# Five adaLN groups moved into the latent's feed-forward, ScalarE's squares one unit later, a norm spread over five units

## The chip, the cores and the metric

The kernel runs on 8 cores of one Trainium2 chip, two dies of four cores (0 to 3 and 4 to 7). All cores run the same program, each on its own share of the tokens. The metric is the device time of the slowest core, in microseconds. The engines' short names are PE (TensorE), DVE (VectorE), ACT (ScalarE), SP (SyncE, which here issues the transfers); PEld is TensorE's weight load.

## What is computed

Two layers of a diffusion backbone over latent tokens (1024) and context tokens (256), model width 1024, feed-forward width 2816. Layer 0 mixes tokens by a Conformer convolution, layer 1 by windowed attention with grouped queries, in which the latent also reads the context's keys. Cut to what matters:

```python
for i in range(DEPTH):                                  # 2 layers
    sh1, sc1, g1, sh2, sc2, g2 = adaln_params(c, ada_w[i], ada_b[i])      # silu(c) @ w + b, split in six
    a = rms_norm(h, norm_g[i, 0]) * (1.0 + sc1) + sh1
    ac = rms_norm(hc, norm_g[i, 0]) * (1.0 + csc1) + csh1                 # the same with c_ctx
    y, yc = conformer_conv(a), conformer_conv(ac)       # layer 0; layer 1: windowed_gqa(a, ac)
    h = h + g1 * rms_norm(y, norm_g[i, 1])
    f = conv_ffn(rms_norm(h, norm_g[i, 2]) * (1.0 + sc2) + sh2)
    h = h + g2 * rms_norm(f, norm_g[i, 3])
    # and hc in the same way, in layer 0

def conv_ffn(h, w_up, conv_w, conv_b, w_down):
    z = depthwise_conv(h @ w_up, conv_w, conv_b)        # three taps
    gate, val = jnp.split(z, 2, axis=-1)
    return (jax.nn.silu(gate) * val) @ w_down
```

## The kernel before

Each core holds 128 latent tokens with a halo, 388 columns in the first layer, and all 256 context tokens. Activations lie with the model width on the partitions, as 8 tiles (KT = 8) of 128 channels.

**Units.** The weights are streamed as 254 units of 512 KB or a little less. A unit has up to 8 k-tiles of 128x128, and TensorE makes one output tile from it. SP's queue loads units into a ring of three (`raw`, 3 slots). For the units of layer 0 and of the projections for keys, ScalarE makes the high part of the weights (`w_hi`, L642) and VectorE the rest (`w_lo`, L1025), two units ahead of the product, into three slots. TensorE then makes three products per k-tile: high by high, low by high, high by low (L1544; L1574 and L1582 for a pair of units made at once). Such a unit is 24 matmuls with 8 k-tiles, 21 with 7. Other units ("plain") are used as loaded.

The order of units is written out in `plan()`: 0 to 15 the convolution's gated input, 16 to 23 its output product for the latent, 24 to 39 the first up-projections of the latent's feed-forward (two units per gate tile), 40 to 47 its first down-projection, which uses the products of the gate (the ring `z_hi`, `z_lo`) of the tiles before it, 48 to 61 more up-projections, 62 to 69 the second part of the down-projection, and so on; 74 to 81 the convolution's output for the context, 102 to 115 up-projections of the context and 116 to 123 its first down-projection; 168 to 179 the projections for queries, keys and values (12 units, t = 0 to 11; the keys are t = 8 and 9), 180 to 187 the attention's output product, and 188 to 253 the second layer's feed-forward. In an up-projection ScalarE evicts the product with the middle tap (L863), VectorE adds the other taps (L1331, L1334), ScalarE applies SiLU (L869) or makes the high part of the product, VectorE multiplies (L1340) and makes the low part (L1344).

**Modulation groups.** The adaLN product is cut into 48 groups of 1 MB of weights. A group is loaded by SP (`ada_slot`, three slots, from `adastream`, 8 KB in one piece per partition), TensorE makes 16 fp32 matmuls from it (`ada`, L1638) into a bank, ScalarE copies the row out (`row_out`, L656), TensorE turns the row onto partitions (`turn`, 4 matmuls, L1645), and VectorE makes the shift, scale and gate from some groups at a time (`modulation`). `ADA_BEFORE_LOAD` names the unit's load ahead of which a group's transfer stands in SP's queue. The last five groups, 43 to 47, serve layer 1 alone. Their transfers stand ahead of the load of unit 27, their products on TensorE between the sums of the norm ahead of the latent's feed-forward (`pre_sum(joins[0])`) and the first pair of up-projection units, and their row copies on ScalarE here:

```python
            join_piece(joins[0], PRE_INV)
            for g in range(ADA_JOIN + 3, N_MOD):
                row_out(g)
            join_piece(joins[0], LOW, range(KT))
```

**Joins.** The norm, gate and residual between two sub-layers is a join, cut in five kinds of pieces: POST_INV and POST (the norm of the sub-layer's output and the update of the stream h; L1134, L1073 on VectorE, the square for the next norm's sum on ScalarE, L688), PRE_INV, PRE and LOW (the next norm: VectorE scales, L1081, ScalarE makes the high part, L674, VectorE the low part of the input `a_both`, L1090). `joins[0]` is the latent's between mixer and feed-forward, `joins[2]` the latent's between its feed-forward and layer 1, `joins[3]` the context's there. `pieces_at()` places the pieces at units; at that unit ScalarE and VectorE do their share in `beside(u)`. Join 2 has one POST tile at each of units 116 to 123. Join 3 has its PRE of all eight tiles and the first four LOW at the query unit t = 2, the other LOW at t = 3.

**Tile T** holds 8 tiles of 645 columns and is used for the convolution's output, squares and scaled inputs; the latent has its first 388 columns. ScalarE's and VectorE's instruction order is the program's order, so a waiting instruction holds all behind it.

Of the kernel before, what the change touches and what calls it, by code (L numbers as in the profile page):

```python
# [16 lines left out]
F32 = mybir.dt.float32  # L17
# [57 lines left out]
ADA_CONV = ADA_FIRST + ADA_IN_GLU  # L75
ADA_NORM = ADA_CONV + 6
ADA_JOIN = ADA_NORM + 2
CONV_WAIT = {0: 3, KT - 1: 3}
ADA_AT_START = 4
FIRST_UNITS = 2  # L80
# [87 lines left out]
def pieces_at():  # L168

    at = {}  # L170

    def place(j, u, kind, tiles=()):
        at.setdefault(u, []).append((j, kind, tiles))

    first = CM_C + KT
    place(1, first + 1, POST_INV)
    for m, tiles in enumerate(((0, 1, 2), (3, 4, 5), (6, 7))):
        place(1, first + 1 + m, POST, tiles)
    place(1, first + 5, PRE_INV)
    for m, tiles in enumerate(((0, 1), (2, 3, 4), (5, 6, 7))):  # L180
        place(1, first + 5 + m, PRE, tiles)
    for m in range(4):
        place(1, first + 6 + m, LOW, (2 * m, 2 * m + 1))
    place(2, C_UP + 2, POST_INV)
    first = down_unit(0, 0, 1)["u"]
    for k in range(KT):
        place(2, first + k, POST, (k,))
    place(2, first + KT + 3, PRE_INV)
    first = down_unit(1, 0, 1)["u"]
    for k in range(KT):  # L190
        place(2, first + k, PRE, (k,))
        place(2, first + k + 1, LOW, (k,))
    first = AT["qkv"]
    place(3, first, POST_INV)
    place(3, first, POST, range(KT))
    place(3, first + 2, PRE_INV)
    place(3, first + 2, PRE, range(KT))
    place(3, first + 2, LOW, range(4))
    place(3, first + 3, LOW, range(4, KT))
    return at  # L200


PIECES_AT = pieces_at()
POST_SUM_AT = {CM_C + KT: 1, C_UP: 2, AT["qkv"]: 3}
PRE_SUM_AT = {CM_C + KT + 4: 1, down_unit(0, 0, 1)["u"] + KT + 1: 2, AT["qkv"] + 2: 3}
CONV_ITEMS = KT * ((CW + 1) // 2)
# [2 lines left out]
def conv_items_at(u):  # L209

    if AT["cm"] <= u < AT["cm"] + KT:
# [3 lines left out]

LN_SQUARES_AT = {CM_C - 9 + i: (2 * i, 2 * i + 1) for i in range(4)}
LN_SUMS_AT = CM_C - 6
ADA_BEFORE_LOAD = {n + 2 * KT: gs for n, gs in {3: range(ADA_CONV, ADA_JOIN), 6: range(ADA_JOIN, ADA_JOIN + 3),
                                             11: range(ADA_JOIN + 3, N_MOD)}.items()}
WARMING = 6  # L220


# [36 lines left out]
def ada_plan():  # L259

    used, plan = {}, []
    for g in range(N_MOD):
        if g < ADA_AT_START:
            s = ADA_SLOTS + g
        else:
            s = (g - ADA_AT_START) % ADA_SLOTS
        before = used.setdefault(s, [])
        plan.append((s, len(before) + 1, before[-1] if before else None))
        before.append(g)
    return plan  # L270
# [21 lines left out]
def backbone(nc, xg, xh, wstream, adastream, vec, consts, bconsts, edges, rope, out):  # L292
    with ExitStack() as ctx:
# [65 lines left out]
        lin = [sb(f"lin{j}", [P, G], F32, rC + 2720 * (4 + j)) for j in range(2)]  # L359
        gate = [sb(f"gate{j}", [P, G], F32, rC + 2720 * (6 + j)) for j in range(2)]  # L360
        ada_row = sb("ada_row", [P, 2, 2 * P], F32, rC + 2720 * 8)
        silu_c = sb("silu_c", [P, KT, 32], F32, rC + 2720 * 8 + 2048)
        assert rC + 2720 * 8 + 3072 <= rR + qs_at + 2 * NQ * NQT * 4 and 4 * G <= 2720
        z1_hi = sb("z1_hi", [P, FT, OWN], F32R, rR)
        z1_lo = sb("z1_lo", [P, FT, OWN], F32R, rR + FT * OWN * 4)
        assert 2 * FT * OWN * 4 <= Z_RING * ZN * 8
# [20 lines left out]
        bcst = sb("bcst", [P, 3 * P + W_LAT], BF16, take((3 * P + W_LAT) * 2))  # L387
        edge = sb("edge", [P, 64], F32, take(256))
        mod = [sb(f"mod{l}", [P, 2, 48], F32, take(384)) for l in range(2)]
        eps_t = sb("eps_t", [P, 1], F32, take(4))  # L390
        warm = sb("warm", [P, 8], F32, take(32))
        soft = sb("soft", [P, 5, 17], F32, take(5 * 17 * 4))
# [15 lines left out]
        loaded0 = [sem(f"loaded0_{j}") for j in range(RAW)]  # L408
        loaded1 = [sem(f"loaded1_{j}") for j in range(DEEP)]
        ada_loaded = [sem(f"ada_loaded{j}") for j in range(ADA_SLOTS)]  # L410
        ada_came = [sem(f"ada_came{j}") for j in range(ADA_AT_START)]
        hi_ready, lo_ready = sem("hi_ready"), sem("lo_ready")
        unit_done, out_act = sem("unit_done"), sem("out_act")
# [73 lines left out]
        def ada_at(g):  # L487

            s, times, before = ADA_PLAN[g]
            if s < ADA_SLOTS:  # L490
                return ada_slot[s], ada_loaded[s], times, before
            return ada_early[s - ADA_SLOTS], ada_came[s - ADA_SLOTS], times, before

        def edge_tile(n):

            return 4 if n % 2 == 0 else 0

        def row_bank(g):

            return 5 + g % 2  # L500
# [45 lines left out]
        def _(sp):  # L546
# [19 lines left out]
            def ada(g):  # L566
                to, came, _, before = ada_at(g)
                if before is not None:
                    sp.wait_ge(ada_used, before + 1)
                sp.dma_start(to[:], adastream[g]).then_inc(came, 16)  # L570

            sp.dma_start(cst[:], consts).then_inc(ones_loaded, 16)
# [58 lines left out]
        def _(act):  # L631
# [20 lines left out]
            def row_out(g):  # L652
                act.wait_ge(ada_used, g + 1)
                if g > 1:
                    act.wait_ge(ada_turned, g - 1)
                A(ada_row[:, g % 2], PS[:, row_bank(g), 0:2 * P], ACT.Copy).then_inc(row_ready, 1)  # L656

            def warm_roots(n):

# [40 lines left out]

            def beside(u):

                for j, kind, tiles in PIECES_AT.get(u, ()):
                    join_piece(joins[j], kind, tiles)

            act.wait_ge(zeros_set, 1)
# [113 lines left out]
            join_piece(joins[0], POST, range(KT))  # L820
            ahead(AT["up0"])
            join_piece(joins[0], PRE_INV)
            for g in range(ADA_JOIN + 3, N_MOD):
                row_out(g)
            join_piece(joins[0], LOW, range(KT))


# [21 lines left out]
            for x in UNITS[AT["up0"]:AT["qkv"]]:  # L849
                u, part = x["u"], x["part"]  # L850
                ahead(u)
                ctx_norm(u)
                beside(u)
                n_z = Z_AT[part][1] - Z_AT[part][0]
                if x["name"] == "cm":
                    cm_out(x)
                elif x["name"] == "up0":
                    e, f, j, b = x["e"], x["f"], x["j"], x["bank"]
                    if e >= 2:
                        act.wait_ge(zl_done if j else prod_done, e - 1)  # L860
                    act.wait_ge(unit_done, u + 1)
                    tap = 4 * (f + FT * j)
                    A((cv if j else cg)[e % 2][:, 0:n_z], PS[:, b, 1:1 + n_z], ACT.Identity, scale=col("cw0", tap + 1),  # L863
                      bias=col("cw0", tap + 3)).then_inc(centre_tap, 1)
                    if j == 0:
                        if e:
                            zh(e - 1)
                        act.wait_ge(gate_tap, 2 * e + 2)
                        A(cg[e % 2][:, 0:n_z], cg[e % 2][:, 0:n_z], ACT.Silu).then_inc(silu_done, 1)  # L869
                else:  # L870
                    n, yn = x["n"], ys[part][:, x["n"]]
                    if x["g"] == 0:
                        act.wait_ge(unit_done, u + 1)
                        A(yn[:, 1:1 + n_z], PS[:, x["bank"], 0:n_z], ACT.Copy).then_inc(out_act, 1)
                    if x["g"] == LAST:
                        if n == 0:
                            if part:
                                zh(NPASS - 1)
                            warm_roots(3)
                        lo, hi = PARTS[part]  # L880
                        act.wait_ge(y_added, x["added"])
                        A(T[:, n, lo:hi], yn, ACT.Square).then_inc(squared_out, 1)
# [133 lines left out]
        def _(dve):  # L1016
# [357 lines left out]
            for x in UNITS[AT["up0"]:AT["qkv"]]:  # L1374
# [3 lines left out]
                if u == CM_C + KT:  # L1378
                    running_sum(joins[1], KT - 1)
                elif u == C_UP:  # L1380
                    running_sum(joins[2], KT - 1)
                elif u == AT["up0"] + 2:
                    modulation(1, 0, 48, N_MOD, 2 * KT + 2)
                beside(u)
                conv_ctx(conv_items_at(u) - (1 if x["name"] == "up0" and conv_items_at(u) else 0))
# [140 lines left out]
        def _(pe):  # L1526
# [103 lines left out]
            def ada(g):  # L1630

                weights, came, times, _ = ada_at(g)
                pe.wait_ge(came, 16 * times)
                if g >= ADA_FIRST + 2:
                    turn(g - 2)
                for k in range(KT):
                    c = 32 * (k % 4)
                    last = MM(PS[c:c + 32, row_bank(g), 0:2 * P], silu_c[:, k, :], weights[:, k, :], start=(k < 4), stop=(k >= 4),  # L1638
                              tile_position=(0, c))
                last.then_inc(ada_used, 1)  # L1640

            def turn(g):
                pe.wait_ge(row_ready, g + 1)
                for r, (l, f) in enumerate(ada_tiles(g)):
                    last = MM(sums_of_tile(g)[:, 2 * P * l + 2 * f:2 * P * l + 2 * f + 2], ada_row[:, g % 2, r * P:(r + 1) * P], vec_sb[:, VEC["pick"][0]:VEC["pick"][0] + 2],  # L1645
                              start=True, stop=True)
                last.then_inc(ada_turned, 1)

# [90 lines left out]
            ada(ADA_JOIN + 1)  # L1739
            ada(ADA_JOIN + 2)  # L1740
            pre_sum(joins[0])
            for g in range(ADA_JOIN + 3, N_MOD):
                ada(g)
            turn(N_MOD - 2)
            turn(N_MOD - 1)
            masked_tile = lambda k: pe.wait_ge(masked, k + 1)
            pair(UNITS[AT["up0"]:AT["up0"] + 2], lambda k: a_hi[:, k], lambda k: a_lo[:, k], wide[0], (masked_tile, masked_tile))
            for x in UNITS[AT["up0"] + 2:AT["qkv"]]:
# [12 lines left out]
                beside(x["u"])  # L1761
                if x["u"] == LN_SUMS_AT:
                    ln_sums(1)

            def after(t):

# [277 lines left out]
```

## Time and profile before

| what | us |
|---|---|
| median of 3 runs (1182.1 to 1198.29) | 1182.91 |
| the profiled execution's own time | 1182.1 |
| its span, on core 4, the slowest | 1180.2 |
| shortest span of a core (core 6) | 1153.9 |
| TensorE busy on core 4 | 1081.9 (92%) |
| VectorE busy | 852.0 (72%) |
| ScalarE busy | 532.1 (45%) |

The span runs from a core's first to its last instruction. Busy shares are means over stages with different limits, so what a wait costs is read in its own stage. In a timeline the brackets hold an engine's idle time before the instruction and the instruction that ended it; the chain of waits is followed back from the last instruction, at each step to what released it. The granted clock is the share of TensorE's full 2.4 GHz that the chip gave.

### The profile page before, as it was taken

The page shows a single profiled execution, that of the slowest core. Times are in us where ns is not written, and L with a number is a line of the kernel's source. Part 1 is how long each engine was busy: PE and PEld are TensorE (multiplying, and loading weights), DVE is VectorE, ACT ScalarE, POOL GpSimd, SP SyncE. Part 2 cuts the span into 40 slices and gives each one's busy share as a digit, 9 for nine tenths or more (in the row PEclk, how much of TensorE's full clock was granted, in tenths as well). Part 3 has the DMA queues.
Part 4 walks back from the last instruction along what each step waited for, and adds up shares of the span by engine and source line. Part 5 has one row for each costly group of instructions (what it writes and reads, how often), then busy time and mean ns, then how long its engine had stood idle before and what let it go on. Part 6 is the DMA issues. An engine that isn't in the chain of part 4 may idle for free.

```text
span 1180.2 us, 18341 instructions; the slowest of 8 cores (1153.9 to 1180.2 us)
## 1 busy us (share of the span) xinstructions
PE 1081.9 (92%) x7186; PEld 988.0 (84%) x7186; DVE 852.0 (72%) x1653; ACT 532.1 (45%) x963; POOL 15.5 (1%) x27
## 2 busy tenths in 40 slices
PE   6999999889899999899999998899987978889997
PEld 4688887487699999898988998789986866789996
DVE  2799999889688998878577577589867644155554
ACT  4332222264344344427565464466554465244444
POOL 0000000000000000000000000000000012000000
PEclk9899999777788899998999999999999999868887
DMA  9777877784233343332523344446453250657860
GB/s 290 244 214 225 258 232 213 229 272 157 111 93 105 109 141 107 96 120 90 177 72 127 126 146 141 141 139 200 164 160 109 84 178 1 206 166 266 266 239 18
DMA packets 46100, 189.77 MB, mean 161 GB/s; under 512 B 5184, under 2 KB 6464, under 8 KB 39744
## 3 DMA queue, kind: packets, MB, share of 16 engines
q1 hardware_dynamic: 46016, 188.62, 49.5%
q8 instruction: 57, 0.93, 0.3%
q14 instruction: 27, 0.22, 0.1%
HBM read 188.07 MB, written 0.52 MB: 160 GB/s over the span
## 4 chain that ended last, share of the span: by engine, by line
PE 54%; DVE 28%; ACT 10%; issue 3%; DMA 3%; SPq 0%; ACTq 0%; DVEq 0%
PE PS L1544 28%; PE PS L1601 10%; DVE w_lo L1025 9%; ACT w_hi L642 4%; PE PS L1638 4%; PE PS L1611 2%; DMA ada_slot<-adastream 2%; DVE even_c L1251 2%; DVE odd_c L1251 2%; PE PS L1910 2%; DVE inv L1034 2%; DVE cg L1334 2%; DVE cv L1334 2%; DVE cg L1331 1%; DVE cv L1340 1%
## 5 line engine op out<-in xcount | busy, mean ns | idle before, releaser
L1544 PE MATMUL PS<-a_both,w_hi 128*128 128x258 f32 (+1 forms) x1728 | 401.2, 322 | 17.9 <-DVE w_lo L1025 13.8
L1544 PEld LDWEIGHTS PS<-a_both,w_hi 128*128 128x128 f32 x1728 | 303.7, 197 | 28.5 <-DVE w_lo L1025 23.7
L1025 DVE TENSOR_TENSOR w_lo<-raw,w_hi 128x1024 fp32r<-128x1024 f32 (+1 forms) x194 | 232.4, 1199 | 90.7 <-ACT w_hi L642 90.4
L1544 PE MATMUL PS<-a_both,w_lo 128*128 128x258 f32 (+1 forms) x864 | 270.0, 318 | 0.0
L642 ACT ACTIVATE w_hi<-raw 128x1024 fp32r<-128x1024 f32 (+1 forms) x194 | 199.6, 1030 | 19.8 <-PE PS L1544 15.4
L1544 PEld LDWEIGHTS PS<-a_both,w_lo 128*128 128x128 f32 x864 | 169.4, 197 | 0.4
L1544 PE MATMUL PS<-z_hi,w_hi 128*128 128x386 f32 (+1 forms) x352 | 111.8, 320 | 10.3 <-DVE w_lo L1025 7.6
L1544 PE MATMUL PS<-z_hi,w_lo 128*128 128x386 f32 (+1 forms) x352 | 109.7, 314 | 0.0
L1601 PEld LDWEIGHTS PS<-n,raw 128*128 128x128 f32 x704 | 99.6, 227 | 4.7 <-issue 3.0
L1544 PE MATMUL PS<-z_lo,w_hi 128*128 128x386 f32 (+1 forms) x352 | 103.0, 314 | 0.4 <-DVE z_lo L1344 0.4
L1601 PE MATMUL PS<-n,raw 128*128 128x130 f32 x704 | 99.8, 312 | 2.7 <-DVE n L1099 2.7
L1544 PEld LDWEIGHTS PS<-z_hi,w_hi 128*128 128x128 f32 x352 | 68.0, 193 | 14.1 <-DVE w_lo L1025 11.2
L1225 DVE SCALAR_TENSOR_TENSOR even<-zp_l,vec_sb,even 128x388 f32<-128x388 f32 x120 | 73.9, 616 | 0.0
L1225 DVE SCALAR_TENSOR_TENSOR odd<-zp_l,vec_sb,odd 128x388 f32<-128x388 f32 x112 | 69.0, 616 | 0.0
L1544 PEld LDWEIGHTS PS<-z_hi,w_lo 128*128 128x128 f32 x352 | 67.9, 193 | 0.0
L1544 PEld LDWEIGHTS PS<-z_lo,w_hi 128*128 128x128 f32 x352 | 65.9, 193 | 0.6 <-DVE z_lo L1344 0.6
L869 ACT ACTIVATE cg<-cg 128x386 f32<-128x386 f32 (+1 forms) x44 | 20.8, 473 | 85.5 <-DVE cg L1334 85.5
L1251 DVE SCALAR_TENSOR_TENSOR even_c<-zp_c,vec_sb,even_c 128x256 f32<-128x256 f32 x120 | 57.4, 478 | 0.1
L1544 PE MATMUL PS<-g_hi,w_hi 128*128 128x338 f32 x224 | 54.7, 325 | 0.7 <-ACT lin L748 0.7
L1645 PEld LDWEIGHTS PS<-vec_sb,ada_row 128*128 128x128 f32 x192 | 28.9, 212 | 30.5 <-DMA ada_slot<-adastream 15.1
L1251 DVE SCALAR_TENSOR_TENSOR odd_c<-zp_c,vec_sb,odd_c 128x256 f32<-128x256 f32 x112 | 53.5, 477 | 0.0
L1638 PE MATMUL PS<-ada_slot,silu_c 128*32 128x256 f32 x704 | 53.1, 424 | 0.0
(257 smaller groups left out, 1568.3 us busy)
## 6 DMA issues: line engine op xcount, KB each, us to landing
raw<-wstream SPq DMA_DIRECT2D x222, 512.0 KB, 4.4
ada_slot<-adastream SPq DMA_DIRECT2D x44, 1024.0 KB, 8.1
raw<-wstream SPq DMA_DIRECT2D x32, 448.0 KB, 3.4
ada_early<-adastream SPq DMA_DIRECT2D x4, 1024.0 KB, 19.4
xin<-xg SPq DMA_DIRECT2D x4, 676.0 KB, 9.7
h<-xh SPq DMA_DIRECT2D x1, 2584.0 KB, 16.3
out<-y SPq DMA_DIRECT2D x4, 128.0 KB, 2.0
vec_sb<-vec SPq DMA_DIRECT2D x1, 421.5 KB, 12.4
```

What stands on the lines that cost most here:

```text
L642: A(parts_of(u)[0][:, 0:nt], raw[:, 0:nt], ACT.Copy).then_inc(hi_ready, 1)
L1025: TT(lo[:, 0:nt], raw[:, 0:nt], hi[:, 0:nt].bitcast(F32), ALU.subtract).then_inc(lo_ready, 1)
L1034: last = nc.vector.reciprocal(inv[:, lo:hi], tot[:, lo:hi])
L1225: STT(acc[:], src, tap, acc[:], ALU.mult, ALU.add).then_inc(done, 1)
L1251: STT(acc[:], src, tap, acc[:], ALU.mult, ALU.add).then_inc(done, 1)
L1334: STT(dst, PS[:, b, 2:2 + n_z], col("cw0", tap + 2), dst, ALU.mult, ALU.add).then_inc(done, 1)
L1544: last = MM(PS[:, b + i, 0:n], w[:, k, :], mv(k)[:, c:c + n], start=start, stop=stop)
L1601: last = MM(PS[:, x["bank"] + i, 0:n], raw[:, k], moving(k)[:, c:c + n], start=(k == 0), stop=(k == nt - 1))
L1611: last = MM(PS[:, bank + i, 0:w // parts], ones, tile(k)[:, i * (w // parts):(i + 1) * (w // parts)], start=(k == 0), stop=(k == n - 1))
L1638: last = MM(PS[c:c + 32, row_bank(g), 0:2 * P], silu_c[:, k, :], weights[:, k, :], start=(k < 4), stop=(k >= 4), tile_position=(0, c))
L1645: last = MM(sums_of_tile(g)[:, 2 * P * l + 2 * f:2 * P * l + 2 * f + 2], ada_row[:, g % 2, r * P:(r + 1) * P], vec_sb[:, VEC["pick"][0]:VE ...
L1910: MM(PS[:, 4 + half, :], z1_hi[:, f], w[:, 4 * half:4 * half + 4], start=(f == 0 and w is w_high), stop=False)
```

## The change

Three things are changed. (1) The five late groups, 43 to 47 (`ADA_LATE` = 43), are loaded into the first 256 columns of the tile T, in rows of 1 KB, one at a time: the first when the eight inputs of the up-projection are finished (`masked`), each other when the one before is used. Their transfers stand ahead of the loads of units 31, 38, 45, 52 and 59, their products on TensorE behind units 30, 37, 44, 51 and 58, their row copies on ScalarE in the unit after that, behind the split, and their turns on TensorE behind that unit. The rows lie in columns 256 to 383 of T. VectorE's modulation step from them moves from unit 26 to unit 61. The silu of the condition gets space of its own. (2) ScalarE's squares of join 2 are made one unit after VectorE's update of the tile. (3) Join 3 scales two tiles in each of the query units t = 3 to 6, and makes two low parts in each of t = 4 to 7.

```diff
+ADA_LATE = ADA_JOIN + 3
+LATE_EVERY = 7
...
-    place(3, first + 2, PRE, range(KT))
-    place(3, first + 2, LOW, range(4))
-    place(3, first + 3, LOW, range(4, KT))
+    for m in range(4):
+        place(3, first + 3 + m, PRE, (2 * m, 2 * m + 1))
+        place(3, first + 4 + m, LOW, (2 * m, 2 * m + 1))
...
+def squares_behind(u):
+
+    here = [piece for piece in PIECES_AT.get(u, ()) if piece[0:2] != (2, POST)]
+    return [piece for piece in PIECES_AT.get(u - 1, ()) if piece[0:2] == (2, POST)] + here
...
+LATE_AT = {AT["up0"] + 6 + LATE_EVERY * i: ADA_LATE + i for i in range(N_MOD - ADA_LATE)}
 ADA_BEFORE_LOAD = {n + 2 * KT: gs for n, gs in {3: range(ADA_CONV, ADA_JOIN), 6: range(ADA_JOIN, ADA_JOIN + 3),
-                                             11: range(ADA_JOIN + 3, N_MOD)}.items()}
+                                             }.items()}
+ADA_BEFORE_LOAD.update({u + 1: (g,) for u, g in LATE_AT.items()})
...
+        if g >= ADA_LATE:
+            plan.append((None, g - ADA_LATE + 1, g - 1 if g > ADA_LATE else None))
+            continue
...
-        silu_c = sb("silu_c", [P, KT, 32], F32, rC + 2720 * 8 + 2048)
+        silu_c = sb("silu_c", [P, KT, 32], F32, take(KT * 32 * 4))
...
+            if s is None:
+                return T[:, :, 0:2 * P], ada_late, times, before
...
+        def row_at(g):
+
+            if g < ADA_LATE:
+                return ada_row[:, g % 2].rearrange("p (a b) -> p a b", b=P)
+            return T[:, 2 * (g % 2):2 * (g % 2) + 2, 2 * P:3 * P]
...
                 if before is not None:
                     sp.wait_ge(ada_used, before + 1)
+                elif g == ADA_LATE:
+
+                    sp.wait_ge(masked, KT)
                 sp.dma_start(to[:], adastream[g]).then_inc(came, 16)
...
-                A(ada_row[:, g % 2], PS[:, row_bank(g), 0:2 * P], ACT.Copy).then_inc(row_ready, 1)
+                A(row_at(g), PS[:, row_bank(g), 0:2 * P].rearrange("p (a b) -> p a b", b=P), ACT.Copy).then_inc(row_ready, 1)
...
-                for j, kind, tiles in PIECES_AT.get(u, ()):
+                for j, kind, tiles in squares_behind(u):
...
             join_piece(joins[0], PRE_INV)
-            for g in range(ADA_JOIN + 3, N_MOD):
-                row_out(g)
             join_piece(joins[0], LOW, range(KT))
...
                 ahead(u)
+                if u - 1 in LATE_AT:
+                    row_out(LATE_AT[u - 1])
...
-                elif u == AT["up0"] + 2:
+                elif u == max(LATE_AT) + 3:
                     modulation(1, 0, 48, N_MOD, 2 * KT + 2)
...
-                if g >= ADA_FIRST + 2:
+                if ADA_FIRST + 2 <= g < ADA_LATE:
                     turn(g - 2)
...
             pre_sum(joins[0])
-            for g in range(ADA_JOIN + 3, N_MOD):
-                ada(g)
-            turn(N_MOD - 2)
-            turn(N_MOD - 1)
+            turn(ADA_LATE - 2)
+            turn(ADA_LATE - 1)
...
+                if x["u"] in LATE_AT:
+                    ada(LATE_AT[x["u"]])
+                elif x["u"] - 1 in LATE_AT:
+                    turn(LATE_AT[x["u"] - 1])
```

## Rows read from the trace of the kernel before

**Rows 1.** Cores, the span from the first to the last instruction, mean granted clock.
```profile
core 1: 1179.5 us, clock 0.937
core 2: 1160.7 us, clock 0.958
...
core 4: 1180.2 us, clock 0.915
```

**Rows 2.** Core 4, two stretches: busy time and instructions by engine, clock, DMA share.
```profile
327.00:430.00 103.00, 101.33 (x511) 98.36 (x510) 92.56 (x185) 43.30 (x64) 0.00 (x0) 0.85 0.34 108
1046.00:1180.00 134.00, 127.47 (x818) 120.07 (x816) 69.80 (x165) 58.98 (x119) 0.00 (x0) 0.80 0.61 204
```

**Rows 3.** Chain of waits, core 4, 280 to 360: start, duration, what.
```profile
302.75 7.73 DMA ada_slot<-adastream
...
313.75 0.62 ACT a_both L674
...
350.99 1.23 DVE w_lo L1025
...
359.76 1.05 ACT w_hi L642
```

**Rows 4.** Timeline of VectorE, 280 to 345; idle before in brackets.
```profile
302.54 1.69 DVE L1081 SCALAR_TENSOR_TENSOR T<-h,mod,inv 128x388 f32<-128x388 f32 x3
314.39 0.62 DVE L1090 SCALAR_TENSOR_TENSOR a_both<-T,mod,a_both 128x388 fp32r<-128x388 f32 x1 [10.16 <-ACT a_both L674]
```

**Rows 5.** Core 1, the first of those stretches.
```profile
327.00:430.00 103.00, 94.34 (x514) 89.73 (x513) 92.31 (x185) 43.63 (x64) 0.00 (x0) 1.00 0.36 110
```

**Rows 6.** Chain of waits, core 4, 716 to 790.
```profile
731.13 1.09 DVE w_lo L1025
732.73 0.63 DVE h L1073
734.18 0.85 ACT w_hi L642
735.06 1.09 DVE w_lo L1025
...
752.41 3.16 PE PS L1544 x24
```

**Rows 7.** Chain of waits, core 4, 885 to 960.
```profile
906.41 3.25 DVE T L1081 x8
909.66 1.59 DVE a_both L1090 x4
...
923.77 8.79 PE PS L1544 x48
```

**Rows 8.** Timeline of VectorE, 884 to 942.
```profile
917.12 0.29 DVE L1424 TENSOR_TENSOR cg<-rb,rope_sb 128x130 f32<-128x130 f32 x1 [0.34 <-ACT rb L920]
917.66 0.29 DVE L1426 TENSOR_TENSOR cv<-PS,rope_sb 128x130 f32<-128x130 f32 x1 [0.25 <-PE PS L1781]
...
922.49 1.23 DVE L1025 TENSOR_TENSOR w_lo<-raw,w_hi 128x1024 fp32r<-128x1024 f32 x1
```

**Rows 9.** Timeline of TensorE, 280 to 345.
```profile
285.68 0.58 PE L1645 MATMUL PS<-vec_sb,ada_row 128*128 128x2 f32 x4
286.19 1.26 PE L1638 MATMUL PS<-ada_slot,silu_c 128*32 128x256 f32 x16
```

**Rows 10.** Chain of waits over the whole span, a later stretch.
```profile
801.84 29.43 PE PS L1544 x243
```

**Rows 11.** Timeline of TensorE, 726 to 729.
```profile
728.34 0.39 PE L1544 MATMUL PS<-z_hi,w_hi 128*128 128x256 f32 x1 [1.06 <-DVE w_lo L1025]
```

**Rows 12.** Timeline of ScalarE, 280 to 345.
```profile
313.47 0.38 ACT L656 ACTIVATE ada_row<-PS 128x256 f32<-128x256 f32 x1 [3.06 <-PE PS L1638]
```

**Rows 13.** DMA issues: count, KB each, median us from issue to landing.
```profile
raw<-wstream SPq DMA_DIRECT2D x222, 512.0 KB, 4.4
ada_slot<-adastream SPq DMA_DIRECT2D x44, 1024.0 KB, 8.1
```

More of the change, by code:

```diff
@@ L217 @@
 LN_SUMS_AT = CM_C - 6
+LATE_AT = {AT["up0"] + 6 + LATE_EVERY * i: ADA_LATE + i for i in range(N_MOD - ADA_LATE)}
 ADA_BEFORE_LOAD = {n + 2 * KT: gs for n, gs in {3: range(ADA_CONV, ADA_JOIN), 6: range(ADA_JOIN, ADA_JOIN + 3),
-                                             11: range(ADA_JOIN + 3, N_MOD)}.items()}
+                                             }.items()}
+ADA_BEFORE_LOAD.update({u + 1: (g,) for u, g in LATE_AT.items()})
+assert max(LATE_AT) + 3 < LN_SUMS_AT
 WARMING = 6
@@ L361, in backbone @@
         ada_row = sb("ada_row", [P, 2, 2 * P], F32, rC + 2720 * 8)
-        silu_c = sb("silu_c", [P, KT, 32], F32, rC + 2720 * 8 + 2048)
-        assert rC + 2720 * 8 + 3072 <= rR + qs_at + 2 * NQ * NQT * 4 and 4 * G <= 2720
+        assert rC + 2720 * 8 + 2048 <= rR + qs_at + 2 * NQ * NQT * 4 and 4 * G <= 2720
         z1_hi = sb("z1_hi", [P, FT, OWN], F32R, rR)
@@ L410, in backbone @@
         ada_loaded = [sem(f"ada_loaded{j}") for j in range(ADA_SLOTS)]
+        ada_late = sem("ada_late")
         ada_came = [sem(f"ada_came{j}") for j in range(ADA_AT_START)]
@@ L1644, in turn @@
                 for r, (l, f) in enumerate(ada_tiles(g)):
-                    last = MM(sums_of_tile(g)[:, 2 * P * l + 2 * f:2 * P * l + 2 * f + 2], ada_row[:, g % 2, r * P:(r + 1) * P], vec_sb[:, VEC["pick"][0]:VEC["pick"][0] + 2],
+                    last = MM(sums_of_tile(g)[:, 2 * P * l + 2 * f:2 * P * l + 2 * f + 2], row_at(g)[:, r], vec_sb[:, VEC["pick"][0]:VEC["pick"][0] + 2],
                               start=True, stop=True)
```

## The prediction

> **What bounds the kernel now.** I read the list of cores first [rows 1]. The slowest, core 4, has a span of 1180.2 us; its execution took 1182.1 us, so 1.9 us lie outside the span. The median of the runs is 0.8 us higher, so a sum made against 1182.1 hardly shifts for it. Cores 1 and 4 end some 19 us behind core 2. On core 4 TensorE is granted 0.80 of its 2.4 GHz in the last 134 us [rows 2]; nothing of the change lies there. What counts is how much earlier the slow cores reach that stretch. I then read the chain of waits over the four stretches that the change touches.
>
> Stretch A, the seam between the convolution mixer and its feed-forward: the chain lies 7.73 us on a transfer of modulation weights, and comes back through ScalarE's high part of the feed-forward's input at 313.75 [rows 3]. VectorE shows the gap: three input tiles are scaled at 302.54, then 10.16 us idle until the first low part at 314.39 [rows 4].
>
> Stretch B, the latent's feed-forward behind it. On core 4 TensorE is busy 101.33 of 103 us at a clock of 0.85 [rows 2]: it sets the pace. On core 1, at full clock, it is busy 94.34 [rows 5], and the weight splits and gate arithmetic set the pace.
>
> Stretch C, units 118 to 125, the context's first down-projection. The chain repeats one round, w_lo, h, w_hi, w_lo, 3.93 us long [rows 6]. In the code ScalarE squares the tile that VectorE has just updated (h) before it makes the next w_hi, so each split waits for the update, and TensorE for the split.
>
> Stretch D, the context's norm in the query units. VectorE scales eight tiles in a row and makes the low parts [rows 7], and the split of the first keys' unit comes only at 922.49 [rows 8].
>
> **The change, part by part.**
>
> *A, the late groups leave the seam.* On ScalarE the five row copies no longer stand ahead of the high parts, so the first high part waits for nothing but tile 0's scaling. It takes 0.62 us [rows 3] and lies beside the scaling of tiles 1 and 2, which ends at 302.54 + 1.69 = 304.23 [rows 4]. The first low part then starts there and not at 314.39: all 10.16 us of idle go. TensorE's five groups leave too (products 1.26, a turn 0.58 each [rows 9]), and it is left waiting for the low part. Ends: 8.5, if the first pair of units starts cold and runs on longer, and 11. I take **−10.2**; next late is VectorE's own scaling.
>
> *C, squares one unit later.* ScalarE squares the tile of the unit before, which is ready, so w_hi no longer waits for h. The round falls back to what each engine needs. TensorE: 243 of these matmuls, in a later stretch without stalls, took 29.43 us, 0.1211 each [rows 10]. Units 119 to 125 have 153 (five units of 21, two of 24): 18.53 us. Now they run from 728.34, with 1.06 idle ahead [rows 11], to 752.41 + 3.16 = 755.57 [rows 6]: 28.29 us. Next late is TensorE, at 21 × 0.1211 = 2.54 us a unit; VectorE has w_lo 1.09, h 0.63 and a normalising product, less than 2.54 [rows 6]. If VectorE's waits on ScalarE add 0.5 us in seven units, 6.3 of the gain is left; that is the weak end, 10 the strong one. I take 28.29 − 18.53, **−9.8**.
>
> *D, the context's norm over five query units.* Eight scaled tiles took 3.25 us, four low parts 1.59 [rows 7]. Ahead of the first keys' split VectorE will have done six and four in place of eight and eight, 2 × 0.41 + 4 × 0.40 = 2.4 us less. Two query units in which it idled 0.34 + 0.25 us each [rows 8] now hold work: 1.2 us. The keys' first parts, 48 matmuls in 8.79 us [rows 7], are paced by that split and the next one, which gains less. Ends: 1.5 (one split's share) and 4.4 (half of the 8.79). I take **−3.5**, nearly all of 3.6.
>
> *B, what the late groups cost where they go.* TensorE has 1.26 + 0.58 = 1.84 us for each [rows 9], after units 30, 37, 44, 51 and 58. Up to unit 48, the first down-projection that needs new gate products, there are three: 5.5. On top comes a wait: the turn stands behind one more unit, and the row's copy stands on ScalarE behind the split of the unit after. Unit 31 starts when its split is done, 350.99 + 1.23 = 352.22 [rows 3], and takes 24 × 101.33/511 = 4.8 [rows 2], the group's products end at 352.2 + 4.8 + 1.3 = 358.3, but the split on ScalarE, at 359.76, takes 1.05 [rows 3] and the copy 0.38 [rows 12]: 361.2. So TensorE waits 2.9 us there; later turns find TensorE already behind, and wait less. Core 4's idle time in B hides 103 − 101.33 = 1.7 [rows 2]. Sum: 5.5 + 2.9 − 1.7 = **+6.7**. On core 1 the idle time is 8.7 [rows 5], more than 5.5 + 2.9, and I leave 0.7 there for what falls where no idle time is. Ends: 0.5, and 5 × 1.84 + 2.9 − 1.7 = 10.4 if all five count. Groups 46 and 47 I cost at nothing, since behind unit 48 TensorE again waits for gate products; without that cover they cost 2 × 1.84.
>
> *What else moves.* VectorE's modulation step goes from unit 26 to unit 61, the same few small instructions: nothing, in either place beside TensorE's units. Each 1 MB transfer takes 8.1 us from issue to landing, a unit's weights 4.4 [rows 13]. The five now stand one at a time ahead of a unit's load in SP's queue, past a wait on the group before, which by then is long used. A load is issued up to three units ahead, 3 × 4.8 = 14.4 us, and 8.1 + 4.4 = 12.5 fits. Rows of 1 KB in place of 8 KB: no transfer of that shape is in the trace; the low end is nothing, taken because the DMA engines are busy 0.34 in B [rows 2], the high end is in the slower rival. The first transfer's wait, for eight masked inputs, is over before the load of unit 31 is due.
>
> On the clock: core 4 has 0.85 over B and core 1 1.00 [rows 2, 5]. The Trainium skill, "TensorE: Matmul & The Clock Gate", Part 1, tells of a peak-current limiter that holds a whole die at 13/16 of the clock once three of its cores run dense matmuls. By that rule the denser stretches would slow core 1 too, and its figure would become core 4's sum; the trace bears out a clock near that figure, but not for every core at once.
>
> **The sum**, on core 4: 1182.1 − 10.2 − 9.8 − 3.5 + 6.7 = **1165.3**; I say 1165.
>
> **Rivals.**
>
> *Full clock in B.* If core 4 keeps the clock that core 1 has there, the late groups hide in TensorE's idle time. From core 1's span: 1179.5 + 1.9 − 23.5 + 0.7 = **1158.6**. For it: core 1's own row. Against: core 4's, with the same program, and work that only gets denser.
>
> *Every turn waits.* If ScalarE's copy holds TensorE for 2.9 us at each of three groups up to unit 48, and not at the first alone, B costs 5.5 + 8.7 − 1.7 = 12.5: **1171**. For it: the copy stands behind a split each time. Against: the lag of the first leaves later rows early.
>
> *The stall stays.* If something else than the row copies held the first high part, A gives nothing: **1175**. For it: the chain names only the last wait. Against: tile 0 was scaled by 304 and no other operand is missing.
>
> *Slower.* The transfers in 1 KB rows hold SP's queue, so that the weight loads behind them land late. The cover is 14.4 − 4.4 = 10.0 us; a transfer that takes 10.0 or less costs nothing, each us beyond counts five times, and from 10.0 + 16.8/5 = 13.4 us on the change is a loss. At 20 us: 5 × 10 − 16.8 = 33 lost, **1215**. Against: that is two and a half times the 8.1 of now.
>
> *Clock up at the end.* Core 2 ends 19 us ahead [rows 1]. If the slow cores get its clock behind an earlier start: 1165 − 19 = **1146**.
>
> **How the numbers follow.** Forecast 0.50, full clock in B 0.30, every turn waits 0.08, stall stays 0.03, clock up 0.05, slower 0.04. The range, 1155 to 1171, takes in the forecast's ends in the main, full clock with an error of 3, and the turns; it leaves out 0.05 + 0.04 + 0.03 and some 0.07 of tails. A measurement of this kernel tells about 2% from no change, so faster means under 1159.3: clock up, about 0.19 of the full-clock case, which stands on the border, and 0.10 of the forecast's strong ends: 0.34. Slower by over 2%: 0.04. Within: 0.62.
>
> **What would show each step.** A: VectorE's gap ahead of the first low part under 1 us. C: rounds near 2.6 us, TensorE without gaps. D: the first keys' split 3.5 us nearer to the start of the query units. B: one wait of about 3 us at the first late turn, small ones later; unit 48 some 6.7 us later against unit 24 on core 4. I am wrong if weights in B land late, if the clock of a late core in B or in the last 134 us is another, or if ScalarE's row copies hold the gate arithmetic behind them.

## Result, and the profile after

The changed kernel takes **1175.39 us** (median of 21 runs, 1164.86 to 1185.96) against 1183.57 in 21 runs of the kernel before: a ratio of **0.9916, 95% interval 0.9893 to 0.9939**. The forecast was 1165, 1155 to 1171. Ratios, counts and pairs of cores below take in only executions without one die well behind the other, and where before and changed kernel met low clocks in different executions, pairs of cores with the same clock are compared in place of the ratio.

The profiled execution is the shortest of the 21, 1164.86 us, and not among the 16 that the ratio takes in, so it shows the steps and not the median. Its list of cores:

```profile
core 1: 1160.1 us, clock 0.933
core 2: 1145.0 us, clock 0.950
...
core 4: 1163.0 us, clock 0.915
```

Core 4 has the clock that it had before [rows 1], and is 17.2 us shorter: the 17 of the sum. That agreement is partly luck, as the table at the end of this section shows.

The seam. VectorE's timeline answers to [rows 4]: no idle time stands ahead of the first low part any more, where there were 10.16 us.

```profile
297.93 1.69 DVE L1107 SCALAR_TENSOR_TENSOR T<-h,mod,inv 128x388 f32<-128x388 f32 x3
299.53 0.62 DVE L1116 SCALAR_TENSOR_TENSOR a_both<-T,mod,a_both 128x388 fp32r<-128x388 f32 x1
```

The late groups. TensorE's timeline: the first group's products, then its turn, which waits 2.70 us for ScalarE's copy of the row. The last group's turn, at 479.57, waits again, 4.07; the three between don't wait. Core 1, at full clock, waits longer at the first, 4.33 us, and is granted 0.50 from 350 to 354.

```profile
337.27 1.26 PE L1664 MATMUL PS<-T,silu_c 128*32 128x256 f32 x16
346.23 0.69 PE L1671 MATMUL PS<-vec_sb,T 128*128 128x2 f32 x4 [2.70 <-ACT T L682]
470.00 1.07 PE L1664 MATMUL PS<-T,silu_c 128*32 128x256 f32 x16
479.57 0.61 PE L1671 MATMUL PS<-vec_sb,T 128*128 128x2 f32 x4 [4.07 <-ACT T L682]
```

What the copy itself waits for stands on ScalarE's timeline. The split ahead of it comes behind the gate's SiLU, which idles 3.25 us for VectorE's taps; at 477.78, ahead of the last turn, it is the same 3.25 us.

```profile
344.43 0.53 ACT L895 ACTIVATE cg<-cg 128x386 f32<-128x386 f32 x1 [3.25 <-DVE cg L1360]
344.86 1.04 ACT L668 ACTIVATE w_hi<-raw 128x1024 fp32r<-128x1024 f32 x1
345.81 0.36 ACT L682 ACTIVATE T<-PS 128x256 f32<-128x256 f32 x1
```

The squares. The chain's round of w_lo, h and w_hi [rows 6] is gone; from unit 117 on it is one run of TensorE, 0.1215 us a matmul:

```profile
715.79 1.10 DVE w_lo L1051
...
716.94 23.70 PE PS L1570 x195
740.64 5.21 PE PS L1637 x16
```

The norm. The chain from 890 on answers to [rows 7]: pairs of tiles between the query units, the first keys' split at 903.84, and the keys' first part bound by the second split only:

```profile
893.75 0.88 DVE T L1107 x2
896.60 0.88 DVE a_both L1116 x2
...
903.84 1.23 DVE w_lo L1051
...
908.60 1.24 DVE w_lo L1051
909.88 4.51 PE PS L1570 x24
914.61 5.79 PE PS L1570 x48
```

The transfers in 1 KB rows land sooner than the others, 7.2 us, and from 330 to 480 no engine of cores 1 and 4 waits for a transfer:

```profile
ada_slot<-adastream SPq DMA_DIRECT2D x39, 1024.0 KB, 8.5
...
T<-adastream SPq DMA_DIRECT2D x5, 1024.0 KB, 7.2
```

The end of a unit's last matmul in the two profiled executions, on core 4 and on core 1, which has the full clock in the feed-forward apart from the waits (changed minus before, us, negative is earlier; a step is the difference of two such numbers):

| up to unit | core 4 | step | core 1 | step |
|---|---|---|---|---|
| 23, ahead of the seam | −4.6 | | +0.1 | |
| 24, behind the seam | −13.8 | A −9.2 | −10.4 | A −10.5 |
| 48, first down-projection past | −6.9 | B +6.9 | −8.4 | B +2.0 |
| 118, context's feed-forward | −5.0 | B +1.9 | −5.6 | B +2.8 |
| 125 | −14.9 | C −9.9 | −15.5 | C −9.9 |
| 167, ahead of the queries | −14.7 | | −16.2 | |
| 177 | −18.2 | D −3.5 | −19.7 | D −3.5 |
| 253 | −17.3 | +0.9 | −19.2 | +0.5 |

On core 4 the 4.6 us up to unit 23 aren't counted as the change's: it touches nothing ahead of unit 23, and core 1 moved by 0.1 there. Without them core 4's steps sum to −12.7, so the 17.2 was luck by 4.6 us.

### The profile page after: what moved, and what is told of

It reads as the page before. It is cut to its first block, busy times and chain, and to the rows that moved or that the text cites. A ratio compares the mean times of both kernels' runs of the same rounds, so it can differ in the third digit from the quotient of the medians.

```text
span 1163.0 us, 18338 instructions; the slowest of 8 cores (1135.2 to 1163.0 us)
## 1 busy us (share of the span) xinstructions
PE 1073.2 (92%) x7186; PEld 987.5 (85%) x7186; DVE 852.6 (73%) x1653; ACT 533.2 (46%) x963; POOL 15.5 (1%) x27
## 4 chain that ended last, share of the span: by engine, by line
PE 59%; DVE 26%; ACT 9%; issue 3%; DMA 3%; SPq 0%; DVEq 0%; ACTq 0%
PE PS L1570 32%; PE PS L1627 10%; DVE w_lo L1051 7%; ACT w_hi L668 4%; PE PS L1664 3%; PE PS L1637 2%; DVE inv L1060 2%; PE PS L1938 2%; DVE odd_c L1277 2%; DVE even_c L1277 2%; PE PS L1733 1%; DVE cg L1360 1%; PE PS L1671 1%; DMA ada_slot<-adastream 1%; PE PS L1608 1%
## 5 line engine op out<-in xcount | busy, mean ns | idle before, releaser
L1570 PE MATMUL PS<-z_hi,w_hi 128*128 128x386 f32 (+1 forms) x352 | 110.8, 318 | 2.8 <-ACT z_hi L859 2.5
L1570 PE MATMUL PS<-z_lo,w_hi 128*128 128x386 f32 (+1 forms) x352 | 103.1, 315 | 0.4 <-DVE z_lo L1370 0.4
L1570 PE MATMUL PS<-g_hi,w_lo 128*128 128x338 f32 x224 | 53.0, 318 | 0.0
L889 ACT ACTIVATE cg<-PS,vec_sb 128x386 f32<-128x386 f32 (+1 forms) x44 | 27.0, 615 | 52.6 <-PE PS L1570 46.6
## 6 DMA issues: line engine op xcount, KB each, us to landing
h<-xh SPq DMA_DIRECT2D x1, 2584.0 KB, 16.2
```

Of the source, the lines that this page charges most:

```text
L1570: last = MM(PS[:, b + i, 0:n], w[:, k, :], mv(k)[:, c:c + n], start=start, stop=stop)
```

## Experiments

Two theories from the start. **Clock:** the steps are worth what the table says, and the rest is taken by a lower granted clock on some cores. **Waits:** the rest is lost in the late groups' own waits, which differ from run to run at one clock. A third, called cover theory in the later expectations, was added after the first experiments: what a core loses at a low clock ahead of the seam was hidden before by the wait there, and what it loses behind it by TensorE's idle time. The 21 runs list the spans and clocks of all cores, alike in neighbours (0 and 1, 2 and 3, ...). The experiments fell on several chips: on five all cores normally stand at 0.955, on others pairs are lower, as on the one of the prediction.

**The changed kernel again, and one part at a time** on one chip. Edits: `late_only` is the changed kernel with

```diff
-    for m in range(4):
-        place(3, first + 3 + m, PRE, (2 * m, 2 * m + 1))
-        place(3, first + 4 + m, LOW, (2 * m, 2 * m + 1))
+    place(3, first + 2, PRE, range(KT))
+    place(3, first + 2, LOW, range(4))
+    place(3, first + 3, LOW, range(4, KT))
...
-                for j, kind, tiles in squares_behind(u):
+                for j, kind, tiles in PIECES_AT.get(u, ()):
```

and the other two are the kernel before with one of these in reverse: `norm_only` the first, `squares_only` the second (with the function `squares_behind`).

> The changed kernel unaltered, to see a second profile of it. Clock theory: of the runs, those with a slowest core near 0.915 of the full clock end near 1165 us (the 17 us of the sum), those with one near 0.89 near 1175; a profile of the second kind shows two neighbouring cores at about 0.81 in one more stretch than core 4 had before (which were two, 251 to 411 and the last 134 us), and the same unit times elsewhere. Waits theory: the runs differ in the waits of the late groups between units 30 and 60 by some 10 us at one and the same clock.

> Only the five late groups are moved; squares and norm as before. By steps at an equal clock: seam -10, feed-forward +5 to +9, so 1 to 5 us under before. Clock theory: the runs spread as far as those of the whole change if the seam's 10 us of idle on all cores was what kept a stretch of the clock up, and do not if it was the wait in the squares. Waits theory: the spread of the whole change, 20 us, is all here, and is seen in units 30 to 60.

> Only ScalarE's squares one unit later. At an equal clock 9.8 us under before: 1173.5. Clock theory: if the denser stretch lowers the clock of a pair of cores in the context's feed-forward behind 730 us, half or more of that is given back and the runs spread by 10 us or more. Waits theory: the full 9.8 with the narrow spread of before.

> Only the context's norm spread over five query units. At an equal clock 3.5 us under before: 1180. Clock theory and waits theory both: no change of the clock from so short a stretch, spread as before (about 3 us without the odd run).

Before 1166.36 here, all cores near 0.955.

| kernel | median us | ratio, 95% interval | saved |
|---|---|---|---|
| all three parts | 1147.38 | 0.9841 (0.9828 to 0.9854) | 19.0 |
| late groups | 1160.51 | 0.9945 (0.9931 to 0.9958) | 5.9 |
| squares | 1156.62 | 0.9925 (0.9912 to 0.9938) | 9.7 |
| norm | 1162.62 | 0.9969 (0.9960 to 0.9979) | 3.7 |

The parts sum to 19.3, the whole is 19.0, and the whole spreads by only 1.4 us. The waits theory falls: the same instructions with the same waits keep 19 us here. Squares and norm are as forecast. The late groups are 3.6 us short of the 9.5 (10.2 less 0.7) that the working gives for full clock. The saved column goes by medians of all executions; by the ratio their part is 6.4 and 3.1 short.

**No late groups, and turns one unit later** on another chip at 0.955. `no_late` is the kernel before with squares and norm changed; `turn_later` is the changed kernel with

```diff
-                elif u == max(LATE_AT) + 3:
+                elif u == max(LATE_AT) + 4:
...
-                elif x["u"] - 1 in LATE_AT:
-                    turn(LATE_AT[x["u"] - 1])
+                elif x["u"] - 2 in LATE_AT:
+                    turn(LATE_AT[x["u"] - 2])
```

> The changed kernel once more, beside the two that follow. Clock theory: where the slowest cores of before stand at 0.955 of the clock, as in the first four experiments, the change is worth 19 us (1166 to 1147); where they stand near 0.915, as in the runs of the prediction, it is worth 17 at the same clock, but its own slowest cores are often at 0.89 and it keeps only about 8. Waits theory is already against the four: the parts, -5.9, -9.7 and -3.7, add up to the whole there.

> Squares and norm as changed, the five late groups back at the seam. Without loss of clock 13.4 us under before (9.7 + 3.7). If the seam's idle time is what keeps the clock up where it is low at all, this kernel keeps its full gain there and its slowest cores do not fall under 0.91; if the denser context's feed-forward lowers the clock, they do.

> The changed kernel with each late group's turn on TensorE one unit later. In the changed kernel TensorE waited 2.7 to 4.3 us for a row copy at unit 32 and about 4 at unit 60, and not at the other three. Both waits should go: 3 to 8 us under the changed kernel where TensorE then has nothing else to wait for; no change if the gate products or the splits come no earlier for it.

Before 1166.29; the changed kernel 1149.04, 0.9849 (0.9832 to 0.9866); without late groups 1153.03, 0.9886 (0.9865 to 0.9907), 13.3 us and so the 13.4 of the two parts; **turns later 1145.28, 0.9812 (0.9795 to 0.9830)**, 3.8 us under the changed kernel; in its trace no turn waits more than 0.2 us for a row. What the wait at unit 60 cost is seen in windows of core 5: the changed kernel of the first experiment from 470 to 490 and 478 to 486 (us, then busy time and instructions of TensorE, its weight loads, VectorE, ScalarE, GpSimd, clock, DMA share, GB/s):

```profile
470.00:490.00 20.00, 15.95 (x73) 15.63 (x73) 15.51 (x30) 6.18 (x11) 0.00 (x0) 0.83 0.29 93
478.00:486.00 8.00, 7.66 (x27) 7.66 (x28) 6.62 (x12) 1.69 (x4) 0.00 (x0) 0.57 0.35 109
```

and the kernel with the turns later:

```profile
470.00:490.00 20.00, 18.43 (x104) 17.77 (x103) 17.61 (x35) 8.50 (x14) 0.00 (x0) 1.00 0.36 97
```

73 matmuls in place of 104. The pause of 4.05 us isn't all: behind it the clock is 0.57 over 8 us in which TensorE is busy for 7.66, near the lower of the two levels (1.2 GHz, 0.50); without the pause it stays at 1.00.

**A chip on which pairs are low**: the changed kernel, and squares alone.

> The changed kernel again, with a look for a chip on which before's slowest cores stand near 0.915 of the clock, as in the runs of the prediction. There the clock theory expects before near 1183, this near 1175 with its slowest cores near 0.89, and in the profile two neighbouring cores at about 0.81 in a stretch in which before had the full clock. Where all cores stand at 0.955: 1166 and 1148, as twice seen.

> Squares alone again, beside it. On a chip with a low clock: if the denser context's down-projection is what lowers the clock further, this kernel keeps less than 5 of its 9.8 us and has slowest cores under 0.90; if the seam is, it keeps all 9.8. At 0.955: 1166 and 1156.5.

Before 1182.13; the changed kernel 1170.58 (1162.87 to 1179.97), four runs, too few for a ratio, one of them with a pair near 0.89; squares alone 1172.05, 0.9937 (0.9892 to 0.9982), by medians the full 10 us, and no core under 0.908. So nothing here says that the denser down-projection loses to the clock, though the interval reaches down to 2 us of gain.

**Late groups alone and no late groups**, which met a chip at 0.955:

> The late groups alone, for a chip with a low clock. There squares alone kept all of its gain (1182.1 to 1172.1) and no core fell under 0.908, while the whole change spread from 1163 to 1180 with cores down to 0.89. So the loss should be here: cover theory (the wait at the seam, which all cores leave at one time, took up what a core at 0.81 was late before it, and the feed-forward's idle time what it is late behind it) expects the cores at 0.91 to end about 10 us behind those at 0.93, where before they end together, and a time of 1178 to 1184, so next to none of the 5.9 that this part is worth at full clock. Clock theory adds cores near 0.89, which before never shows. On a chip without low clocks: 1160 again.

> Squares and norm without the late groups. Both theories: on a chip with a low clock it keeps its 13.3 us (1182 to 1169), no core under 0.905, and a spread as narrow as before's; so it would be faster there than the whole change (1170 to 1175). If it spreads to 1180 too, the late groups aren't the cause. On a chip without low clocks: 1153.

> The changed kernel beside the two. On a chip with a low clock: about 1175, its slowest cores at 0.91 or 0.89; a profile with a core at 0.89 shows where the third slow stretch lies. Cover theory: up to unit 23 such a core is some 5 us late as it was before, and carries that into unit 24, where before all cores made unit 24 at 326.3 to 326.6. On a chip without low clocks: 1148.

Inconclusive for the clock; they repeat the earlier ones: 0.9953 (0.9938 to 0.9968), 0.9889 (0.9869 to 0.9908), 0.9845 (0.9828 to 0.9861).

**Late groups alone again**, on a chip whose pairs had yet another pattern (in before, one pair near 0.915, one near 0.928, the other two at 0.945):

> The late groups alone, once more for a chip with a low clock, with the expectation as before: the cores at 0.91 end about 10 us behind those at 0.93 (in before together), time 1178 to 1184 against 1182 (cover theory); cores near 0.89 in some of the runs (clock theory). If it ends near 1176 with cores at 0.91 and 0.93 together, both are wrong and the loss lies in the parts' meeting. Without low clocks: 1160.5 against 1166.3.

1182.28 against 1185.14, 0.9972 (0.9949 to 0.9996): about half of the 5.9 us. No pair near 0.89 in the executions that count. The pair at 0.916 ends 5.7 us behind the one near 0.925, in before 3.7 (medians): not the 10 us that the cover theory expected, and not together in before. It supports a loss in the late groups, but can't place it.

**Changed kernel and late groups alone**, on the same chip at another time, with pairs like those of the prediction's chip:

> The changed kernel, for a profile of a core at about 0.89 of the clock. So far, by the mean clock of a pair of cores: at 0.957 before ends near 1163 and this at 1144; at 0.932 (low in the last stretch) 1180 and 1161; at 0.912 (low in the latent's feed-forward too) 1179 and 1169; 0.889 only this, 1175. Cover theory: the second low stretch was free before, since the wait at the seam and the idle time behind it took it up. Clock theory adds: in the 0.889 profile a stretch at 0.81 more than in the 0.912 one, near 400 to 600 or 700 to 900, worth about 7 us.

> The late groups alone beside it. Cover theory: a pair at 0.912 ends 8 to 10 us behind a pair at 0.932 here as well (squares alone: 1169.2 and 1169.7, none). On a chip without low clocks: 1160.5.

Medians 1174.54 and 1176.02, before 1182.13. By the ratio both are slower than before, 1.0082 (1.0043 to 1.0121) and 1.0095 (1.0062 to 1.0128), but the three executions of before in it, 1163 to 1166, met no low pair, and those of the other two kernels did. So nothing is read from it, and pairs are compared below. The profiled execution of the changed kernel holds three kinds of pairs side by side:

```profile
core 0: 1164.3 us, clock 0.928
...
core 2: 1140.6 us, clock 0.957
...
core 4: 1172.7 us, clock 0.891
...
core 6: 1143.6 us, clock 0.956
```

Core 4 in the stretches 240 to 280, 320 to 400, 420 to 470, 484 to 650 and from 1046:

```profile
240.00:280.00 40.00, 39.97 (x208) 39.69 (x212) 37.83 (x84) 22.03 (x36) 0.00 (x0) 0.81 0.65 215
320.00:400.00 80.00, 77.23 (x396) 74.52 (x396) 68.76 (x129) 31.35 (x47) 0.00 (x0) 0.79 0.45 140
420.00:470.00 50.00, 50.00 (x296) 49.16 (x295) 42.76 (x80) 21.14 (x32) 0.00 (x0) 1.00 0.49 154
484.00:650.00 166.00, 162.19 (x871) 158.15 (x870) 119.86 (x218) 86.23 (x140) 0.00 (x0) 0.81 0.32 107
...
1046.00:1160.00 114.00, 114.00 (x742) 108.77 (x741) 60.12 (x139) 49.59 (x101) 0.00 (x0) 0.81 0.68 222
```

and core 2 of the same execution in the fourth of them, with core 4 of before last:

```profile
484.00:650.00 166.00, 157.64 (x924) 153.63 (x923) 123.05 (x220) 90.55 (x146) 0.00 (x0) 0.97 0.35 114
```

```profile
484.00:650.00 166.00, 155.16 (x891) 149.23 (x890) 125.41 (x219) 90.50 (x146) 0.00 (x0) 0.96 0.36 116
```

Core 4 has **a third low stretch, 484 to 650**, which core 4 of before lacked. It begins behind the wait for the last late row: TensorE pauses for 4.06 us, the clock is 0.57 from 478 to 482, and comes back to 0.81 and not to 1.00, while core 2 comes back to 1.00. The pause alone doesn't make it: all eight cores of this execution pause there for 4.0 to 4.1 us, and only cores 4 and 5 stay low (0.81 and 0.82 in this stretch, the others 0.96 and 0.97); in the first profile of the changed kernel cores 4 and 5 pause too and have 0.97 there. By the ends of units core 4 is ahead of core 2 by 3.0 at unit 24, behind by 4.3 at unit 47, still 4.3 at unit 59, 12.3 at unit 95, 12.6 at unit 179 and 32.3 at unit 253. So against core 2 it lost 7.3 us between units 24 and 47, 8.0 in the third low stretch and 19.7 in the last.

Sorting every pair of cores by its mean clock (the run with the other pattern left out: there even pairs at 0.945 of before end near 1170.5, so that the mean clock names other stretches) gives the span of its slower core, median us (pairs):

| clock of the pair, about | before | changed | squares alone | late groups alone |
|---|---|---|---|---|
| 0.955 | 1162.6 (239) | 1144.4 (67) | 1153.2 (36) | 1157.1 (40) |
| 0.932 | 1179.8 (8) | 1161.2 (32) | 1169.5 (8) | 1174.0 (4) |
| 0.912 | 1179.2 (1) | 1169.6 (24) | 1169.2 (4) | none |
| 0.89 | none | 1175.0 (9) | none | none |

The first two rows keep 18 to 19 us. In the third the changed kernel keeps 9.6: before, a pair that is also low in the latent's feed-forward ends with the pairs that aren't, and squares alone show the same in four pairs. With one such pair of before in this list, [rows 1] adds another: core 4 at 0.915 ends within 1 us of core 1 at 0.937. The unit ends say where. From unit 24 to unit 47 the kernel before takes 101.7 or 101.8 us on the six other cores and 102.4 and 102.9 on cores 4 and 5: at its low clock core 4 was busy 101.33 of 103 us [rows 2] and just kept the pace that the weight splits set. The changed kernel takes 103.1 to 103.8 on the six, and 109.3 and 110.8 on cores 4 and 5 (first profile), 110.4 and 110.6 (the profile with core 4 at 0.891). So the low clock there cost about 1 us before and costs 5.5 to 7.7 now; the working had this as B, 6.7 against 0.7.

This is the half of the cover theory on idle time. Its other half, that the wait at the seam hid a low clock, isn't borne out. Before, core 4 was 4.9 us behind core 1 at unit 23 and 0.3 ahead at unit 24; but in the changed kernel, too, cores 4 and 5 take less from unit 23 to unit 24 than the others (33.5 and 34.6 against 36.4 to 38.6; before 43.2 and 43.8 against 46.1 to 49.0). Nor do all cores leave the seam at one time: before, unit 24 ends between 318.9 and 326.6. The 326.3 to 326.6 that an expectation gives for all cores are those of cores 4 and 1.

One pair with late groups alone was near 0.89 too, in an execution that doesn't count here.

**Turns one unit later, for a chip with low pairs**, three times:

> The turns one unit later, for a chip with low clocks. In the profile of a core at 0.891 the third low stretch (484 to 650) begins right behind TensorE's wait for the last late group's row at unit 60; in the same stretch of before TensorE doesn't pause. If a pause followed by dense work is what lowers the clock, this kernel, which has no such wait, shows no pair near 0.89 here; its pairs at 0.932 end near 1157, those at 0.912 near 1165, so 1165 or less against 1182 and about 1175 for the changed kernel. If density alone lowers it, pairs near 0.89 come as often as in the changed kernel (about one run in two) and the time is 1170 or more. On a chip without low clocks: 1145 against 1166.

> The same kernel once more, for a chip with low clocks, with the same expectation: no pair near 0.89 and 1165 or less against 1182 if the pause at unit 60 starts the third low stretch; pairs near 0.89 and 1170 or more if density does. On a chip without low clocks: 1145 against 1166.

> Turns one unit later, last time. In the run before, two pairs were low: one at 0.934 ended at 1161, one at 0.912 at 1170, none near 0.89; too few to tell. On a chip with low clocks: if the pause at unit 60 starts the third low stretch, no pair near 0.89 again and a median of 1160 to 1170 against 1182; if density does, some near 0.89, at 1175 or more. On a chip without low clocks: 1145 against 1166.

1144.94 against 1166.88, 0.9810 (0.9789 to 0.9831); 1154.45 against 1182.77, 0.979 (0.9667 to 0.9913), from three executions of this kernel; 1143.08 against 1166.93, 0.9797 (0.9782 to 0.9813). Besides cores at 0.88 and below, only the second chip had low pairs with this kernel, two, at 0.934 (1161) and 0.912 (1170), none near 0.89. They end where the changed kernel's pairs end at these clocks, and not at the 1157 and 1165 expected. Two pairs are too few to say that the pause starts the third stretch, or that the later turns save nothing at a low clock.

## Why the prediction was wrong

**A, −10.2: right.** 9.2 on core 4, 10.5 on core 1; VectorE's gap is gone.

**C, −9.8, and D, −3.5: right.** 9.9 and 3.5 in the trace, 9.7 and 3.7 by themselves. TensorE is next late in C, as said.

**B: the term was too small.** I had 6.7 on a low core and 0.7 at full clock. Up to unit 48 the low core lost 6.9, with the 2.9 us wait for the first row at 2.70. But "groups 46 and 47 I cost at nothing" was wrong: group 47's turn waits 4 us for its row at unit 60. By then TensorE was no longer behind: ScalarE's SiLU ahead of the row's copy waits for VectorE's taps, as at the first turn, and a slow clock follows the pause. That adds 1.9 on core 4 and 2.8 on core 1, whose total is 4.8. On core 1 the first wait counted as well, 4.33 us where I took idle time to hide 2.9. Where the rows waited can be mended: at full clock, turns one unit later give back 3.8 us. The rival of turns that all wait was nearer at full clock than my forecast, though two of the five waited and not the three that it names.

**The clock of the late cores: the step that failed.** I took core 4's rows of before as those of the changed kernel, said that nothing of the change lies in the stretch that makes cores late, and let the other clock case be only a higher one. What the runs showed in its place: in half of the 16 runs that count on the prediction's chip the slowest core is at 0.88 to 0.89, with a median of 1177.0 against 1173.2 in the other half. The one profile of such a core has a third low stretch, worth 8.0 us, that was neither in the sum nor among the rivals.

That isn't all, as the other half lies above my range too. On core 4, with two low stretches, the steps come to −12.7 and not to −16.8: A is 1.0 and B 2.1 us short, and 0.9 is lost at the end. That makes 1169.4 of the 1165.3. The pairs near 0.912 have a median of 1169.6, with the 1.9 outside the span 1171.5; the 2.1 us between aren't placed. The rest up to 1173.2 comes of the metric, the slowest of several such cores in a run.

The Trainium skill's "TensorE: Matmul & The Clock Gate", Part 1, tells of a peak-current limiter that takes the whole die to 13/16 of the clock, and I gave it no chance of its own. The trace agrees with its figure (0.81) and not with its extent: in the profile above cores 4 and 5 are at 0.891 over the span, and cores 6 and 7 of the same die at 0.956 and 0.958.

**Transfers:** 7.2 us in 1 KB rows; the slower rival was nowhere near. **The full clock** case, 1158.6 from core 1, did not come on this chip; with all cores near 0.955, the change gives 1147 from 1166.

What stays open: what starts the third low stretch, given that the pause at unit 60 alone doesn't, and whether the late groups alone show it.

## What to carry over

Idle time of TensorE hides a low clock: in the feed-forward it took up nearly all of it before, and with the late groups in that idle time each low core lost 5.5 to 7.7 us there. So read a gain separately for each kind of core that the profile lists. Ahead of a prediction, ask not only what the clock is in each stretch, but which cores would have no idle time left to hide a lower one, and whether a stretch that is at full clock now must stay so. Work that is put between dense units must find its operand ready; here one unit more between the row's products and its turn was worth about a fifth of the whole change at full clock.

## What was unexpected in the hardware

The chips differ: with the same kernel before, 1166 us where all cores stand at 0.955 and 1182 where a pair falls to 0.81 in the last stretch. The fall concerns neighbours together, and in single stretches. A pause of 4 us on TensorE costs more than 4 us: behind the one at unit 60 the clock is 0.57 from 478 to 486, on core 5 of the first experiment, which isn't low otherwise.
